# Hybrid decoder layer on eight cores: scans re-placed, S5 data of block 1 turned on TensorE, banks, slots and tail rearranged

**Trace summary.** One profiled execution on the slowest core, in us unless ns is written; L12 is line 12 of the kernel. 1 busy time (PEld: TensorE's weight loads), 2 busy tenths in 40 slices (PEclk: granted clock), 3 DMA queues, 4 the chain that ended last, 5 costly groups with the idle time before them and its releaser, 6 DMA issues.

```text
span 1194.0 us, 18317 instructions; the slowest of 8 cores (1179.8 to 1194.0 us)
## 1 busy us (share of the span) xinstructions
PE 1011.6 (85%) x5824; PEld 480.0 (40%) x5824; DVE 656.4 (55%) x983; ACT 521.3 (44%) x744; POOL 149.0 (12%) x277
## 2 busy tenths in 40 slices
PE   1627759997858988999989999999999999899994
PEld 1214324543323433445434444464434444544441
DVE  6599647345746453666854545838653463322234
ACT  3646453357543362235674443248652342221133
POOL 7111212110110120010001210000000110000011
PEclk9957879998978998999999999999989999999997
DMA  9996999999986846939875648645434656354321
GB/s 201 199 188 120 136 151 233 240 197 192 185 119 165 234 150 181 277 89 231 206 199 151 212 118 241 229 154 160 140 79 112 196 204 213 126 192 142 105 98 71
DMA packets 85422, 204.08 MB, mean 171 GB/s; under 512 B 33168, under 2 KB 36304, under 8 KB 85328
## 3 DMA queue, kind: packets, MB, share of 16 engines
q1 hardware_dynamic: 73008, 161.57, 43.3%
q0 software_dynamic: 11888, 40.74, 23.9%
q10 hardware_dynamic: 432, 0.59, 0.2%
HBM read 204.54 MB, written 44.83 MB: 209 GB/s over the span
## 4 chain that ended last, share of the span: by engine, by line
PE 56%; DVE 13%; issue 12%; ACT 8%; DMA 7%; SPq 2%; POOL 2%; DVEq 0%; ACTq 0%; POOLq 0%
PE ps L802 30%; PE ps L977 6%; PE ps L950 5%; PE ps L1007 4%; PE ps L987 3%; DVE lcx L1353 2%; PE ps L962 2%; SPq L667 2%; DMA slot<-w_bf 2%; DMA slot<-wall 2%; PE ps L809 2%; DMA u_rows<-w 1%; PE ps L997 1%; DMA x_res<-x 1%; ACT hm L1018 1%
## 5 line engine op out<-in xcount | busy, mean ns | idle before, releaser
L802 PE MATMUL ps<-h,slot 128*128 128x512 bf16 x1216 | 280.4, 390 | 11.9 <-ACT ftmp L1018 8.2
L802 PE MATMUL ps<-hm,slot 128*128 128x512 bf16 x896 | 217.6, 393 | 19.3 <-ACT hm L1018 7.4
L802 PEld LDWEIGHTS ps<-h,slot 128*128 128x128 bf16 x1216 | 120.1, 100 | 164.9 <-issue 32.9
L1489 DVE TENSOR_TENSOR hid<-ftmp,ps 128x512 bf16<-128x512 f32 x88 | 59.3, 683 | 165.9 <-ACT ftmp L1018 113.9
L802 PEld LDWEIGHTS ps<-hm,slot 128*128 128x128 bf16 x896 | 87.8, 100 | 133.5 <-issue 41.2
L977 PE MATMUL ps<-slot,hid 128*128 128x512 bf16 x384 | 87.4, 384 | 3.8 <-DVE hid L1489 3.8
L1018 ACT ACTIVATE hid<-ps,hcol 128x512 f32<-128x512 f32 x58 | 39.4, 685 | 108.5 <-PE ps L802 108.5
L1018 ACT ACTIVATE ftmp<-ps 128x512 f32<-128x512 f32 x88 | 51.2, 597 | 73.9 <-PE ps L802 58.9
L1353 DVE SCALAR_TENSOR_TENSOR lcx<-a2r,colp_sb,lcx 128x512 f32<-128x512 bf16 (+1 forms) x96 | 74.2, 772 | 10.3
L987 PE MATMUL ps<-slot,hid 128*128 128x512 bf16 x320 | 73.7, 384 | 0.0
L720 POOL TENSOR_SCALAR rcol<-stat 128x1 f32<-128x1 f32 x80 | 21.8, 272 | 407.5 <-ACT hid L1144 144.1
(11 more groups left out here) (196 smaller groups left out, 1342.6 us busy)
## 6 DMA issues: line engine op xcount, KB each, us to landing
slot<-w_bf SPq DMA_DIRECT2D x185, 512.0 KB, 5.4
slot<-wall POOLq DMA_DIRECT2D x63, 512.0 KB, 14.3
w_bf<-slot SPq DMA_DIRECT2D x52, 512.0 KB, 9.9
x_res<-x SPq DMA_DIRECT2D x16, 512.0 KB, 10.2
out<-x_res SPq DMA_DIRECT2D x16, 512.0 KB, 3.7
w_bf<-wall POOLq DMA_DIRECT2D x11, 512.0 KB, 21.0
stmp<-x SPq DMA_DIRECT2D x10, 512.0 KB, 7.4
gB<-gains SPq DMA_DIRECT2D x8, 512.0 KB, 6.0
```

Of the source, the lines that this page charges most:

```text
L802: mm = e.matmul(bank, lhsT=w[:, c0 + k * step:c0 + k * step + 128], rhs=rhs(k), start=(k == 0), stop=(k == kt - 1))
L1489: e.tensor_tensor(out=blk(hid, i), in0=F(i % 2), in1=bank_of(("fu", b, i)), op=ALU.mult).then_inc(drained_by(("fu", b, i)), 1)
```

**Starting point.**

| what | value |
|---|---|
| three executions | 1193.31, 1257.38, 1199.26 us; median 1199.26 |
| profiled execution, slowest core | 1194.0 us |
| TensorE matmul busy | 1011.6 us (85%) |
| VectorE, ScalarE, GpSimd busy | 656.4, 521.3, 149.0 us (55%, 44%, 12%) |
| mean granted TensorE clock, core 0 | 0.941 |
| chain that ended last | PE 56%, DVE 13%, issue 12%, ACT 8%, DMA 7% |

**Task.**

```python
h = rms_norm(x, g_mix)
z = h @ w_in + b_in                       # 1024 -> 512 + 1024 + 1024 + 1024
u_a, u_b, gate_a, gate_b = split(z)       # the gates through a sigmoid
y_a = s5_mixer(u_a, ...)                  # 32 groups of 16 channels, complex scan of 64 states
                                          # over the sequence, then gelu(y) * sigmoid(gelu(y) @ w_glu + b_glu)
y_b = rglru_mixer(u_b, ...)               # convolution of width 4, two gates by head, real scan
merged = gate_a * (y_a @ w_a_out) + gate_b * (y_b @ w_b_out)
x = x + merged @ w_o
h2 = rms_norm(x, g_ffn)
x = x + (silu(h2 @ w_ffn_gate) * (h2 @ w_ffn_up)) @ w_ffn_down     # hidden width 2816
gate_p = sigmoid(rms_norm(x, g_ple_gate) @ w_ple_gate + b_ple_gate)
e = rms_norm(p @ w_ple, g_ple)            # p: 2048 x 256
out = rms_norm(x + gate_p * e, g_final)
```

**Modification.** Beside the main line, the steps of the next block get other places (for block 1 its S5 scans later and further apart, for blocks 2 and 3 the first S5 scan of a block later by up to one step and the projections `ub` earlier). Block 1's S5 data is turned by the selection matmuls, like block 0's; the matrix `sel` for that moves from the tile of a gain to that of the gate's bias, which is loaded later. SyncE's transfers for blocks 2 and 3 are cut into a write (`bi`, `bo`) and a read (`bj`, `bp`) as steps of their own. The embedding product alternates between two bank pairs and its last step goes one slot later. A slab goes into the slot whose slab ends first. The bias of the gate is added by a matmul over 128 rows (all but one of them zero) instead of one. The output projection waits for merged columns one by one. Two of the transposes of the second normalisation go into other matmul groups. The last tile of block 3 is done in halves of 512 columns, and its two halves are stored by two queues.

```diff
-HALF_COLS = ((1, 2), (0,))
+HALF_COLS = ((0, 1), (2,))
...
 # block 1's steps beside block 0
-                     ("W2", (("ua", 0),)), ("W3", (("ua", 1), ("bi", 0))), ("F2", (("ua", 2), ("ub", 0))), ("F3", (("ua", 3), ("bi", 1), ("ub", 1), ("lc", 0))), ("F4", (("lc", 1), ("ub", 2), ("ri", 0))),
-                     ("F5", (("ri", 1), ("lt", 0), ("lt", 1), ("lg", 0), ("lc", 2), ("ub", 3))), ("F6", (("lq", 0), ("lc", 3),)), ("F7", (("le", 0),)), ("F8", (("ub", 4), ("ri", 2))),
-                     ("F9", (("ri", 3), ("lt", 2), ("lt", 3), ("lg", 1), ("lc", 4), ("ub", 5), ("sxm", 0))), ("F10", (("lq", 1), ("lc", 5),)), ("F11", (("le", 1), ("sxa", 0))), ("F12", (("ub", 6), ("ri", 4), ("sxb", 0))),
-                     ("F13", (("ri", 5), ("lt", 4), ("lt", 5), ("lg", 2), ("lc", 6), ("ub", 7))), ("F14", (("lq", 2), ("sxc", 0), ("lc", 7))), ("F15", (("le", 2), ("sxd", 0))), ("F16", (("ri", 6), ("sym", 0))),
...
+                     ("W2", (("ua", 0),)), ("W3", (("ua", 1),)), ("F2", (("ua", 2), ("ub", 0))), ("F3", (("ua", 3), ("lc", 0))), ("F4", (("ub", 1), ("ut", 0))),
+                     ("F5", (("ri", 0), ("lc", 1), ("ut", 1))), ("F6", (("ub", 2),)), ("F7", (("ri", 1), ("lt", 0), ("lt", 1), ("lg", 0), ("lc", 2))), ("F8", (("ub", 3), ("sxm", 0))), ("F9", (("lq", 0), ("lc", 3), ("sxa", 0))),
+                     ("F10", (("le", 0), ("ub", 4))), ("F11", (("ri", 2), ("sxb", 0))), ("F12", (("ri", 3), ("lt", 2), ("lt", 3), ("lg", 1), ("lc", 4))), ("F13", (("ub", 5), ("sxc", 0), ("sxd", 0))), ("F14", (("lq", 1), ("ub", 6))),
+                     ("F15", (("sym", 0), ("le", 1))), ("F16", (("sya", 0), ("sya", 1), ("syb", 0), ("syb", 1), ("lc", 5))), ("F17", (("zt", 0), ("ri", 4), ("sxm", 1))), ("F18", (("sxa", 1), ("ub", 7),)), ("F19", (("ri", 5), ("lt", 4), ("lt", 5), ("lg", 2), ("lc", 6), ("sxb", 1))),
+                     ("F20", (("sxc", 1),)), ("F21", (("lq", 2),)), ("D0", (("lc", 7), ("le", 2), ("ri", 6), ("sxd", 1))), ("D1", (("ri", 7), ("lt", 6), ("lt", 7), ("lg", 3), ("sym", 1))),
+                     ("D2", (("sya", 2), ("sya", 3), ("syb", 2), ("syb", 3), ("lq", 3))), ("D3", (("le", 3), ("zt", 1))),
+                     ("D6", ()), ("D7", (("glm", 0), ("gle", 0), ("gle", 1), ("glm", 1))), ("D8", (("gle", 2), ("gle", 3)))))
...
-        for i, slot in enumerate(("D2", "D3", "D8", "D9")):
-            at.setdefault(slot, []).extend((("pe", b, i, 0), ("pq", b, i, 0), ("pa", b, i, 0)))
+        for i, (slot, after) in enumerate((("D2", "D3"), ("D3", "D4"), ("D8", "D9"), ("D9", "D10"))):
+            at.setdefault(slot, []).extend((("pe", b, i, 0), ("pq", b, i, 0)))
+            at.setdefault(after, []).append(("pa", b, i, 0))
...
-        for kind, i in (("nt", 1), ("pg", 0), ("ns", 3), ("nt", 2), ("px", 0), ("pg", 1), ("gm", 0), ("nt", 3), ("fq", 0), ("px", 1), ("pf", 0), ("pg", 2), ("fq", 1), ("px", 2), ("pf", 1),
-                        ("pg", 3), ("fq", 2), ("pf", 2), ("px", 3)):
+        for kind, i in (("nt", 1), ("pg", 0), ("ns", 3), ("nt", 2), ("px", 0), ("pg", 1), ("nt", 3), ("fq", 0), ("px", 1), ("pf", 0), ("pg", 2),
+                        ("fq", 1), ("px", 2), ("pf", 1), ("pg", 3), ("fq", 2), ("px", 3), ("pf", 2)):
...
 # bank_table
+        if kind == "e":
+            return 2 * (g[2] % 2), 2
...
-        if kind == "e":
-            return 0, 2
...
 # slots
+    slot_at, before, held = [], {}, {}
+    for n in range(len(slabs)):
+        slot = n if n < NSLOT else min(held, key=lambda q: (ends[held[q]], held[q]))
...
 # TensorE
                 elif kind == "wo":
-                    if i == 0:
-                        e.wait_ge(mrg_v, 8 * (b + 1))
                     bank = bank_for(("wo", b, i))
                     for hf in range(2):
                         for k in range(8):
+                            if i == 0 and hf == 0:
+                                e.wait_ge(mrg_v, 8 * b + k + 1)
...
+                        if i == 1 and j == 3 and k == 14:
+                            norm_turned(b, 1, 0)
...
-                        mm = e.matmul(half, lhsT=ones_row[32 * hf:32 * hf + 1, :], rhs=bpg[32 * hf:32 * hf + 1, :], start=False, stop=True, tile_position=(32 * hf, 0))
+                        mm = e.matmul(half, lhsT=ones_row[:, hf * 128:(hf + 1) * 128], rhs=bpg[:], start=False, stop=True)
...
 # VectorE, last tile
+                elif kind == "px" and b == NB - 1 and i == 3:
...
+                    for hf, name in enumerate(("pg", "pgh")):
+                        et, xt = (a[:, hf * 512:(hf + 1) * 512] for a in (emb(i), xr_tile(i)))
+                        e.wait_ge(pg_a, 4 * b + i + 1 + hf)
+                        e.scalar_tensor_tensor(out=et, in0=bank_of((name, b, i)), scalar=1.0, in1=et, op0=ALU.add, op1=ALU.mult).then_inc(drained_by((name, b, i)), 1)
```

More of the change, by code:

```diff
@@ L62, in order @@
         add(kind, b, i)
+    later = {}
     for b in range(NB):
@@ L171, in order @@
                 add(kind, b, i)
+            if n == NB and kind == "pf":
+                add("po", b, i)
             if kind == "pg":
                 beside(f"P{i}")
-        if n == NB:
+        if n < NB:
+            add("po", b, 0)
+            add("gm", b)
+        else:
             add("fq", b, 3)
             add("pf", b, 3)
+            add("po", b, 3)
     return out
@@ L200, in groups_of @@
         "pe": [("e", b, i)],
-        "pg": [("pg", b, i)],
-        "ut": [("ut", q) for q in range(4)],
-        "zt": [("zt", 2 * i), ("zt", 2 * i + 1)],
+        "pg": [("pg", b, i)] + ([("pgh", b, i)] if b == NB - 1 and i == 3 else []),
+        "ut": [("ut", b, 2 * i), ("ut", b, 2 * i + 1)],
+        "zt": [("zt", b, 2 * i), ("zt", b, 2 * i + 1)],
         "k5": [("G", q) for q in range(4)] if i == 0 else [("Tp", q) for q in range(8)],
@@ L219, in place @@
         kind = g[0]
-        if kind in SCAN_RING:
+        if kind in SCAN_RING or kind in ("ut", "zt") and g[1] > 0:
             base = 0 if low else 2
@@ L228, in place @@
             return 2 * g[2] + g[3] % 2, 1
+        if kind == "e":
+            return 2 * (g[2] % 2), 2
+        if kind == "pg" and g[1] == NB - 1 and g[2] == 3:
+            return 6, 1
+        if kind == "pgh":
+            return 7, 1
         if kind in ("wo", "pg"):
             return 4 + 2 * (g[2] % 2), 2
-        if kind == "e":
-            return 0, 2
         if kind == "dn":
@@ L390, in build_nc @@
             first_use.setdefault(key, n)
+    ends = [dn_steps[end - 1] if isinstance(end, int) else step_of[end] for end in slab_end]
+    slot_at, before, held = [], {}, {}
+    for n in range(len(slabs)):
+        slot = n if n < NSLOT else min(held, key=lambda q: (ends[held[q]], held[q]))
+        if slot in held:
+            before[n] = held[slot]
+        held[slot] = n
+        slot_at.append(slot)
     copy_of, copied, copies, put_at, only_cast = {}, {}, [0] * NSLOT, {}, []
@@ L403, in build_nc @@
     for n in range(NSLOT, len(slabs)):
-        end = slab_end[n - NSLOT]
-        free = dn_steps[end - 1] if isinstance(end, int) else step_of[end]
+        free = ends[before[n]]
         if n in copied or n in only_cast or slabs[n][0] < 0:
@@ L416, in build_nc @@
         count = by_pool if kept else by_sp
-        count[n % NSLOT] += 1
-        landing.append((kept, n % NSLOT, count[n % NSLOT]))
+        count[slot_at[n]] += 1
+        landing.append((kept, slot_at[n], count[slot_at[n]]))
     with ExitStack() as es:
@@ L610, in slot_free @@
         def slot_free(e, n):
-            end = slab_end[n - NSLOT]
+            end = slab_end[before[n]]
             if isinstance(end, int):
@@ L616, in slot_free @@
                 e.wait_ge(*fill_of(end))
-            if n - NSLOT in copied:
-                e.wait_ge(dcopy[n % NSLOT], 16 * copy_of[copied[n - NSLOT]][1])
+            if before[n] in copied:
+                e.wait_ge(dcopy[slot_at[n]], 16 * copy_of[copied[before[n]]][1])
         @block.sync
@@ L692, in sp @@
                     e.dma_start(out=gB[:], in_=gains_d[G_FFN:G_FFN + 1, :].broadcast_to([128, D])).then_inc(dgB, 16)
[L693 removed]
+                elif kind == "po" and b == NB - 1 and i == 3:
+                    e.wait_ge(pf_v, 4 * NB)
+                    e.dma_start(out=out_d[t0 + i * 128:t0 + (i + 1) * 128, 0:512], in_=xr_tile(i)[:, 0:512]).then_inc(dout[i], 16)
+                elif kind == "po":
                     e.wait_ge(pf_v, 4 * b + i + 1)
@@ L748, in pool @@
                     e.dma_start(out=wb_d[entry][:, 0:SLOT], in_=wall_d[entry]).then_inc(dahead, 16)
+                elif kind == "glm" and b == 1 and i == 0:
+                    e.wait_ge(*fill_of(("zt", 1, 3)))
+                    e.dma_start(out=bpg[:], in_=bpg_d).then_inc(dbpg, 16)
                 elif kind == "xq":
@@ L786, in slab, with held_in @@
                 e.wait_ge(*landed(n))
-                return slots[n % NSLOT]
+                return slots[slot_at[n]]
+            def held_in(n):
+                return slots[slot_at[n]]
             def bank_for(group):
```

(54 more changed lines are left out.)

158 lines of the change are left out of this document (95 added, 63 removed), and 11 rows, old and new, of tables (at, out).

**Predicted.** DMA engines were taken to bound the kernel up to 330 us, TensorE from there on. Terms 5 + 9 + 8 + 3 + 6 + 4 + 4.5 - 6 gave 33 us; 29 off 1199 made 1170 us, range 1154 to 1187.

**After the run.** Run time went down by 4.6%.

| | before | after |
|---|---|---|
| executions, us | 1193.31, 1257.38, 1199.26, 1196.29 | 1143.97, 1140.96, 1144.59, 1142.61 |
| median, us | 1197.78 | 1143.29 |
| ratio (95% interval) | | 0.9537 (0.9504 to 0.9570) |
| profiled execution, slowest core | 1194.0 | 1142.4 |

What follows compares the result with a forecast made beforehand.

Steps and rivals of the forecast that it cites:

- the new places of blocks 2 and 3: Moved steps in later blocks: no gain counted, only new stalls of 10 to 15 us as a risk in those blocks' stages.
- The slot order: Moved slab slots: no gain counted, named only as a possible delay of weight transfers between 240 and 360 us.
- The bank pairs: Embedding product waits 5.3 us in all for DVE to empty one bank pair; two pairs counted as 5 us gained.
- the S5 stall: Block 1's S5 output waits 9.9 us for its scan; a later place, reached by turning on TensorE, counted as 9 us gained.
- the clock behind it: Low-clock stretch from 330 to 390 us, granted 0.76 and 0.90, begun by that stall: 8 us of clock counted back.
- The turning's price: Turning block 1's S5 data on TensorE: four batches of 64 matmuls at 1.91 us, counted as 6 us added.
- The discount: Whole program: about four fifths of the summed 33 us should survive new waits, so 29 us were taken off 1199 us.
- The bias matmul over one row: Embedding gate: drain and refill around the one-row matmul cost some 0.2 us each, 32 times, 6 us to gain.
- The output projection waited 5.7 us for merged columns: Output projections started at their first merged column: 4 us gained of the 5.7 us they wait.
- The transposes of the normalisation: Turned normalisation waits 4.8 us; pushing transposes between the gate's matmuls was to gain 3 us.
- The tail behind the last matmul's start: Last tile, held behind another tile's last step on DVE: order and halves give 4 to 5 us, summed as 4.5.
- The strongest way to the other side: Moved scans and slab slots delay weights from 240 to 360 us; later blocks' new stalls eat half the gain: 1185 us.

**Why the prediction was wrong in size.**

The forecast was 1170 us, 29 us faster, with a range from 1154 to 1187; the kernel took 1143.29 us, 54.5 us faster. The direction was right, the gain about half of what was measured.

The main cause of the outcome is that TensorE, which limits the kernel from about 330 us on, waits less for VectorE, ScalarE and late weights, and that its clock is lowered less often behind such waits: between block 0's output projection and block 3's embedding gate its idle time fell by 32.0 us and its busy time by 18.3 us. No one part makes this. By the lengths of the same stages on the profiled core, the new places of the steps (with the turning of block 1's data) gained some 22 us of 51.6, and the other parts 32.7 us, with 2.9 us lost ahead of them. Of the other parts, each put back alone, two bank pairs for the embedding product are worth 9.3 us, the order of the weight slots 7.1 us and the bias matmul over 128 rows 7.0 us; the remaining 9 us (tail, output projection, transposes) weren't taken apart. With all steps of blocks 1 to 3 put back at their old places and nothing else, the new kernel took 1175.11 us, 31.8 us more. That overstates the places, because the old places fit the turned data badly: the stages of block 0 in which block 1's steps stand took 224.9 us then, 208.5 us in the new kernel and 213.6 us in the old one.

**The step that failed: the new places of blocks 2 and 3 were put at nothing.** The forecast gave the moved steps one gain, in block 1, and otherwise counted them as a risk of new stalls. With the steps of blocks 2 and 3 alone put back the kernel took 1156.38 us, 13.1 us more, and 15.6 us more by the stages. The trace before had 20.3 us of waits of feed-forward and S5 output matmuls for evictions (`ftmp`, `hid`) and scan steps (`stmp`), in pieces of 3.2 us at most; after the change 4.0 us are left, all of it ahead of block 0's embedding gate. Steps of ScalarE and VectorE are taken in order, so an eviction stands behind the scan steps hung before it. The terms that were summed were the long single waits and the ones whose cure had its own line in the diff; the small ones were not added up. New waits came as feared, some 8 us (gate matmuls for the convolution and for ScalarE 13.2 us, against 4.8 us for their like before), and the net is still a gain.

**The slot order had no term.** Slabs in the slot that is freed first were held to be a risk alone. The trace before had 6.1 us of waits for slabs, with a clock of 0.78 in the window of the longest; after there are none. With slots by number again the new kernel waits 5.1 us for slabs and takes 7.1 us more by the stages, 6.6 us by medians.

**The bank pairs were worth more than forecast,** 9.3 us (9.2 by medians) where 5 us stood. The 5.3 us behind that figure were waits up to 1080 us only; over the four blocks the embedding product waited 8.0 us, and waits 2.5 us now. The clock isn't the rest of it: with one pair again no window of 8 us from 400 us to the tail has a lowered clock.

**Block 1's terms came to less.** The forecast took 9 us for the S5 stall and 8 us for the clock behind it, and gave 6 us for turning the data: 11 us. The stages of block 0 in which these steps stand gained 5.1 us. The stall went as forecast, from 9.9 to 0.4 us. The clock lost 10.2 us from 328 to 392 us before and loses 5.1 us now, so 5 us came back where 8 were counted. And the turning matmuls wait 2.5 us for ScalarE beside their own time, while a gate matmul waits 4.5 us for ScalarE at 370 us.

**The clock was counted in one place only.** The forecast took the 60 us around the longest stall. Windows of 8 us at a lowered clock sum to 27.3 us before and 8.5 us after, and 12.0 us of that difference of 18.8 us lie behind 400 us, where after the change no window is lowered. Many hung on short waits: 2.03 us of idling at 911 us, then 8 us of full work at 0.79 of the clock.

**The turning's price rested on a misread row.** 64 matmuls in 1.91 us were taken for one batch, and four batches for 6 us, though four times 1.91 is 7.6. That batch ran at a granted clock of 0.50; the same form took 1.11 us at 173.64 us in the same trace. The turning is 64 matmuls of 256 columns and 128 of 128 columns: 4.6 us, from 1.21 us for 32 of the first kind and 1.09 us for 64 of the second. The two errors nearly cancel.

**The discount** for new waits was called a fifth, but 29 of 33 us is an eighth off, the terms add up to 33.5 us, and no row stood behind it. Nor is TensorE busy 85 to 97% of every stretch from 330 us on: it is 63% from 330 to 360 us and 78% from 1100 us on.

**What held.** The bias matmul over one row costs 0.20 us more than one over 128 rows, 6.4 us for 32, where 6 us were forecast; with it put back the kernel took 1149.79 us, 6.5 us more. The output projection waited 5.7 us for merged columns and waits 1.4 us now (4 us forecast). The transposes of the normalisation waited 6.5 us for their rows; now they wait 0.6 us for them and 3.3 us for a bank that the embedding product holds, 2.6 us less (3 us forecast). The tail behind the last matmul's start is 3.1 us shorter (4.5 us forecast, halves and order together).

**Turning and places belong together.** The forecast, and the account of the change above it, called block 1's S5 steps moved later. That was misread: the second scan nearly stays, the first one's steps stand one or two slots earlier, and it is RG-LRU steps (`le`, `ub`) that went back; in the old kernel VectorE was busy 7.60 of the 8 us in which TensorE waited. For blocks 2 and 3 the account named the first scan; the larger move is the second one's, whose parts stand one to four slots later. The forecast also took the turning as the way to the new place. With the data turned on TensorE and the old places, the 9.9 us stall stays, and the turning adds waits of 7.4 us; with the new places of block 1 in the old kernel and the data through HBM, the stall goes but TensorE waits 16.1 us for weights being cast, and the kernel is only 0.5% faster (1193.12 us). Only both together keep a gain in block 0's stages. That it is the turning that keeps the weights in time is the likely reading, since neither the old slots nor the one bank pair, put back alone, brought these waits back; how it does so isn't shown.

**The strongest way to the other side**, slabs delayed between 240 and 360 us, did not come about in the change, but the old kernel with block 1's new places showed it: waits for cast weights of 6.5, 2.4 and 4.0 us at 276, 290 and 307 us, and 3.2 us at 366 us.

**What to carry to other kernels.**

Where engines walk one list in order, add up all small waits of the limiting engine by what they wait for, before pricing a re-placement: here 20.3 us in 17 pieces outweighed the one of 9.9 us that the eye falls on. Add the clock to them: the low windows behind the stalls cost up to over half as much as the stalls (18.8 us against 32.0 us of idle time). And a part put back alone tells what it is worth in the new kernel, not its share of the gain: cut the traces of old, new and put-back kernel at the same matmuls and compare stage by stage.

**What was not expected of the hardware.**

- The clock was lowered behind short waits too: after 2.03 us of idling (block 2's embedding product) the following 8 us had 0.79; behind the wait of 9.9 us a stretch of 8 us had 0.50.
- A matmul over one row between matmuls over 128 rows spaces its neighbours 0.20 us further apart, although its own duration is the same 0.38 us: 2.14 against 1.94 us for nine.
- Selection matmuls at four column positions run side by side: 64 of 128 columns, each listed with 0.22 us at the upper clock, took 1.09 us together, so they start 0.014 us apart; eight transposes of 128 columns over the whole array took 0.61 us, 0.056 us apart.
